# Turned x in pieces on the second queue, plain x in the second group, long and short matmuls alternating by slab

### What does this kernel compute?

```python
for layer in range(DEPTH):                      # DEPTH = 2
    h = rmsnorm(x, g_mix_pre[layer])
    if layer % 2 == 0:
        y = even_mixer(h, w_in_ab[layer // 2], w_out_ab[layer // 2], cos, sin)   # rotary on q and k
    else:
        y = odd_mixer(h, w_in_c[layer // 2], b_f[layer // 2], w_out_c[layer // 2])
    x = x + rmsnorm(y, g_mix_post[layer])
    h = rmsnorm(x, g_mem_pre[layer])
    memn = rmsnorm(mem, g_mem_kv[layer])
    y = memory_cross_attention(h, memn, w_mq[layer], w_mk[layer], w_mv[layer], w_mo[layer])
    x = x + rmsnorm(y, g_mem_post[layer])
    h = rmsnorm(x, g_ffn_pre[layer])
    y = conv_ffn(h, w_up[layer], conv_w[layer], conv_b[layer], w_down[layer])    # u = h @ w_up, gated
    x = x + rmsnorm(y, g_ffn_post[layer])

def rmsnorm(x, g):
    return x * lax.rsqrt(jnp.mean(x * x, axis=-1, keepdims=True) + RMS_EPS) * g
```

### What was edited?

The turned x is stored so that each slab's piece is one block, and its pieces are issued by ScalarE, on its own queue, the first slab's tile by tile and each later one a step or two ahead of its use. The plain x, rotary tables and identity are issued by ScalarE late in the first group or at the start of the second; masks and taps are issued by SyncE behind the second group's weights. Each of four chunks of x has its own semaphore, and the squares, the angles, sine and cosine and the first group's `qk_evac` are done inside the second group (steps 0, 1, 2, 4; 0; 3; 5), and its transposes at step 7 instead of step 3. In `slab_turned` even slabs run the eight long matmuls and then the eight short ones, odd slabs the other way round.

```diff
@@ SyncE
             sp.dma_start(raw[:, 0, 0, :], w_in_ab[0][0:P, 0:N]).then_inc(first_w[0], 16)
-            sp.dma_start(x_t[:, 0, :], x_turned[:, 0, :]).then_inc(x_turned_landed[0], 16)
...
-                    if L == 0:
-                        at = slice(SLAB_KT * s, SLAB_KT * (s + 1))
-                        sp.dma_start(x_t[:, at, :], x_turned[:, at, :]).then_inc(x_turned_landed[s + 1], 16)
                     slab(qkv + s, (qkv + s) % RING, w_in[s * SLAB_KT * P:(s + 1) * SLAB_KT * P, 0:N])
-                    if L == 0 and s >= GS - D_GROUPS:
-                        c = slice((s - GS + D_GROUPS) * N, (s - GS + D_GROUPS + 1) * N)
-                        sp.dma_start(x_sb[:, :, c], x[0, :, c].rearrange("(h p) n -> p h n", p=P)).then_inc(x_landed, 16)
...
+                if L:
+                    load_tables()
                 groups(qkv + GS, w_in, [N], GS)
+                if L == 0:
+                    load_tables()
@@ ScalarE
+            def load_x_turned(s):
+                act.dma_start(x_t[:, SLAB_KT * s:SLAB_KT * (s + 1), :], x_turned[s]).then_inc(x_turned_landed[s + 1], 16)
+            def load_x(c):
+                cols = slice(c * N, (c + 1) * N)
+                act.dma_start(x_sb[:, :, cols], x[0, :, cols].rearrange("(h p) n -> p h n", p=P)).then_inc(x_landed[c], 16)
...
                 if sub == SUBS[0]:
-                    first_hi(2)
-                    split(n + 3, (n + 3) % RING)
-                    first_hi(3)
+                    for s in (2, 3):
+                        load_x_turned(s + 1)
+                        split(n + s, (n + s) % RING)
+                        first_hi(s)
...
                 for s in range(2, GS):
+                    if sub == SUBS[0] and s + 3 < GS:
+                        load_x_turned(s + 3)
+                    if sub == SUBS[0] and s == 4:
+                        load_rope()
+                    if sub == SUBS[0] and s >= 5:
+                        load_x(s - 5)
                     split(n + s + 2, (n + s + 2) % RING)
                     if sub == SUBS[0]:
                         if s + 2 < GS:
                             first_hi(s + 2)
...
+                def first_group(n):
+                    for s in range(GS):
+                        if s == 0:
+                            load_x(3)
+                        if s in (0, 1, 2, 4):
+                            x_squares(mix, (0, 1, 2, 4).index(s))
+                        if s == 3:
+                            act.wait_ge(sem("angles"), 1)
+                            act.activation(sin_t[:], ang[:, 4], ACT.Sin).then_inc(sem("tables"), 1)
...
+                        if s == 5:
+                            qk_evac(0, 0)
...
+                        ahead(n + s, s)
+                    qk_store(0)
@@ VectorE
+                def first_group(n):
+                    for s in range(GS):
+                        if s == 0:
+                            angles()
+                        if s == 5:
+                            qk_evac(0, 0)
+                        ahead(n + s, s)
+                    qk_store(0)
@@ TensorE
+                if (k0 // SLAB_KT) % 2 == 0:
+                    wide()
+                    last = narrow()
+                else:
+                    narrow()
+                    last = wide()
                 last.then_inc(slab_used, 1)
...
-                qk_group(1, 1, n + GS)
+                qk_group(1, 1, n + GS, 3 if L else GS - 1)
@@ host
+    x = x.reshape(P, GS, SLAB_KT, SEQ).transpose(1, 0, 2, 3)
```

More of the change, by code:

```diff
@@ L205, in build @@
         m_turned_landed = [sem(f"m_turned_landed_{m}") for m in range(KT // SLAB_KT)]
-        x_landed = sem("x_landed")
+        x_landed = [sem(f"x_landed_{c}") for c in range(D_GROUPS)]
         ident_landed = sem("ident_landed")
@@ L370, in _ @@
                         sp.dma_start(raw[:, 0, 1, :], w_in[P:2 * P, 0:N]).then_inc(raw_landed[0], 16)
-                        sp.dma_start(x_t[:, 1, :], x_turned[:, 1, :]).then_inc(x_turned_landed[1], 16)
                         continue
-                    if L == 0:
-                        at = slice(SLAB_KT * s, SLAB_KT * (s + 1))
-                        sp.dma_start(x_t[:, at, :], x_turned[:, at, :]).then_inc(x_turned_landed[s + 1], 16)
                     slab(qkv + s, (qkv + s) % RING, w_in[s * SLAB_KT * P:(s + 1) * SLAB_KT * P, 0:N])
-                    if L == 0 and s >= GS - D_GROUPS:
-                        c = slice((s - GS + D_GROUPS) * N, (s - GS + D_GROUPS + 1) * N)
-                        sp.dma_start(x_sb[:, :, c], x[0, :, c].rearrange("(h p) n -> p h n", p=P)).then_inc(x_landed, 16)
[L380 to L384, removed]
                 if L:
@@ L388, in _, with load_tables @@
                 small = LS(L, "tables_landed")
-                sp.dma_start(masks[:, 0, :], causal_mask).then_inc(small, 16)
-                sp.dma_start(masks[:, 1, :], dilated_mask).then_inc(small, 16)
-                sp.dma_start(convT[:].rearrange("p t c -> p (t c)"), conv[L]).then_inc(small, 16)
+                def load_tables():
+                    sp.dma_start(masks[:, 0, :], causal_mask).then_inc(small, 16)
+                    sp.dma_start(masks[:, 1, :], dilated_mask).then_inc(small, 16)
+                    sp.dma_start(convT[:].rearrange("p t c -> p (t c)"), conv[L]).then_inc(small, 16)
+                if L:
+                    load_tables()
                 groups(qkv + GS, w_in, [N], GS)
+                if L == 0:
+                    load_tables()
                 pair = 2 * GS
@@ L454, in ahead, with load_rope @@
                 split(n + AHEAD, (n + AHEAD) % RING if s is None else (s + AHEAD) % RING)
+            def load_x_turned(s):
[3 more added lines that the diff above has]
+                act.dma_start(x_sb[:, :, cols], x[0, :, cols].rearrange("(h p) n -> p h n", p=P)).then_inc(x_landed[c], 16)
+            def load_rope():
+                act.dma_start(ident[:], identity).then_inc(ident_landed, 16)
+                with nc.allow_non_contiguous_dma(reason="positions, once"):
+                    act.dma_start(pos_i[:], positions[0].rearrange("(h p) -> p h", p=P)).then_inc(angles_landed, 16)
+                act.dma_start(invf[:], inv_freq).then_inc(angles_landed, 16)
             def first_hi(s):
@@ L486, in x_squares @@
                 if sub == SUBS[0]:
-                    act.wait_ge(x_landed, 16 * D_GROUPS)
+                    act.wait_ge(x_landed[c], 16)
                 for h in range(HALF):
@@ L502, in start @@
             def start(sub, n):
-                split(n + 2, (n + 2) % RING)
                 if sub == SUBS[0]:
-                    first_hi(2)
-                    split(n + 3, (n + 3) % RING)
-                    first_hi(3)
+                    for s in (2, 3):
+                        load_x_turned(s + 1)
+                        split(n + s, (n + s) % RING)
+                        first_hi(s)
                 else:
+                    split(n + 2, (n + 2) % RING)
                     norm_hi(sub, 2)
@@ L523, in start @@
                         x_squares(sub, s - 2)
[L524 to L527, removed]
+                    if s in (GS - 2, GS - 1) and sub[0] != "ffn" and sub != SUBS[0]:
                         gain_chunk(sub, s - (GS - 2))
@@ L568, in _ @@
                     act.dma_start(gT[:].rearrange("p a l k -> p (a l k)"), gains).then_inc(gains_landed, 16)
+                    for kt in range(SLAB_KT):
+                        act.dma_start(x_t[:, kt, :], x_turned[0, :, kt, :]).then_inc(x_turned_landed[kt], 16)
+                    load_x_turned(1)
                     act.wait_ge(zeros_set, 1)
@@ L579, in _ @@
                     act.activation(a_hi[:, 1, :], x_t[:, 1, :], ACT.Copy, scale=gain(SUBS[0], 1)).then_inc(first_a[0], 1)
+                    load_x_turned(2)
                     split(1, 1)
@@ L610, in qk_group @@
                         ahead(n + s, s)
+                def first_group(n):
[7 more added lines that the diff above has]
+                            act.activation(sin_t[:], ang[:, 4], ACT.Sin).then_inc(sem("tables"), 1)
+                            act.activation(cos_t[:], ang[:, 5], ACT.Sin, bias=half_pi[:], scale=-1.0)\
+                                .then_inc(sem("tables"), 1)
+                        if s == 5:
+                            qk_evac(0, 0)
+                        if s >= GS - 2:
+                            gain_chunk(mix, s - (GS - 2))
+                        ahead(n + s, s)
+                    qk_store(0)
                 if L == 0:
-                    act.wait_ge(sem("angles"), 1)
-                    act.activation(sin_t[:], ang[:, 4], ACT.Sin).then_inc(sem("tables"), 1)
-                    act.activation(cos_t[:], ang[:, 5], ACT.Sin, bias=half_pi[:], scale=-1.0).then_inc(sem("tables"), 1)
-                qk_group(1, 1, n + GS)
+                    first_group(n + GS)
+                else:
+                    qk_group(1, 1, n + GS)
```

(27 more changed lines are left out.)

### What does the profiler show before the change?

The page is one execution under the profiler, slowest core; times in us unless marked ns, Lnnn a source line. Parts: engine busy times, 40 slices in busy tenths (PEclk is TensorE's granted clock), DMA queues, the critical chain, the costliest instruction groups (busy, mean ns, idle before and its releaser), DMA issues.

```text
span 2488.9 us, 34830 instructions
## 1 busy us (share of the span) xinstructions
PE 2466.0 (99%) x12412; PEld 2091.5 (84%) x12412; DVE 1557.7 (63%) x2165; ACT 1271.9 (51%) x1825; POOL 30.1 (1%) x87
## 2 busy tenths in 40 slices
PE   8999999999999999999999999999999999999998
PEld 6888888888888888888888888888888888888887
DVE  5555665667767677544564456566777776775444
ACT  5445554665555555443454455556655555554443
POOL 0000000000000000000000000000000000000000
PEclk9999999999999999999999999999999999999999
DMA  8557545556666656666566664555566566666565
GB/s 266 185 181 242 168 155 175 175 173 187 185 194 185 194 178 186 216 199 197 181 201 186 189 199 133 165 173 178 170 186 197 176 191 187 192 184 213 190 192 168
DMA packets 244817, 466.23 MB, mean 187 GB/s; under 512 B 17264, under 2 KB 18544, under 8 KB 244720
## 3 DMA queue, kind: packets, MB, share of 16 engines
q1 hardware_dynamic: 237728, 452.30, 58.2%
q10 hardware_dynamic: 6992, 12.65, 1.6%
HBM read 462.79 MB, written 2.10 MB: 187 GB/s over the span
## 4 chain that ended last, share of the span: by engine, by line
PE 95%; DVE 2%; DMA 1%; ACT 1%; issue 0%; SPq 0%; POOL 0%; DVEq 0%; POOLq 0%; ACTq 0%
PE acc L1475 18%; PE acc L1477 18%; PE acc L1476 18%; PE acc L1494 12%; PE aux L1494 6%; PE acc L1498 6%; PE tp L1494 6%; PE aux L1498 3%; PE tp L1498 3%; DVE w_lo L898 1%; PE tp L1676 1%; PE tp L1506 1%; PE acc L1701 1%; ACT w_hi L443 0%; DMA g_post<-in_g_mem_post 0%
## 5 line engine op out<-in xcount | busy, mean ns | idle before, releaser
L898 DVE TENSOR_TENSOR w_lo<-raw,w_hi 128x1024 fp32r<-128x1024 f32 x847 | 1022.2, 1222 | 690.2 <-ACT w_hi L443 689.0
L443 ACT ACTIVATE w_hi<-raw 128x1024 fp32r<-128x1024 f32 x847 | 868.8, 1055 | 459.0 <-PE acc L1477 385.9
L1475 PE MATMUL acc<-w_hi,a_hl 128*128 128x512 f32 x1212 | 480.7, 397 | 11.9 <-DVE a_hl L926 8.8
L1477 PE MATMUL acc<-w_hi,a_hl 128*128 128x512 f32 x1212 | 474.2, 391 | 0.0
L1476 PE MATMUL acc<-w_lo,a_hl 128*128 128x512 f32 x1212 | 473.2, 390 | 0.0
L1494 PE MATMUL acc<-a_hl,w_hi 128*128 128x512 f32 x1344 | 420.4, 394 | 0.0
L1475 PEld LDWEIGHTS acc<-w_hi,a_hl 128*128 128x128 f32 x1212 | 228.5, 189 | 59.4 <-DVE w_lo L898 13.7
L1475 PE MATMUL acc<-w_hi,hid_hi 128*128 128x512 f32 x704 | 274.1, 389 | 0.0
L1476 PE MATMUL acc<-w_lo,hid_hi 128*128 128x512 f32 x704 | 273.9, 389 | 0.0
L1477 PE MATMUL acc<-w_hi,hid_lo 128*128 128x512 f32 x704 | 273.9, 389 | 0.0
L1477 PEld LDWEIGHTS acc<-w_hi,a_hl 128*128 128x128 f32 x1212 | 228.2, 188 | 48.6
(11 more groups left out here) (200 smaller groups left out, 2103.4 us busy)
## 6 DMA issues: line engine op xcount, KB each, us to landing
raw<-in_w_up SPq DMA_DIRECT2D x352, 512.0 KB, 3.9
raw<-in_w_down SPq DMA_DIRECT2D x176, 512.0 KB, 4.7
raw<-in_w_in_c SPq DMA_DIRECT2D x96, 512.0 KB, 4.3
raw<-in_w_in_ab SPq DMA_DIRECT2D x95, 512.0 KB, 4.2
raw<-in_w_out_ab SPq DMA_DIRECT2D x32, 512.0 KB, 4.7
raw<-in_w_out_c SPq DMA_DIRECT2D x32, 512.0 KB, 4.6
raw<-in_w_mk SPq DMA_DIRECT2D x16, 512.0 KB, 3.9
raw<-in_w_mq SPq DMA_DIRECT2D x16, 512.0 KB, 4.0
```

What stands on the lines that cost most here:

```text
L443: act.activation(w_hi[:, s], raw[:, s], ACT.Copy).then_inc(hi_ready, 1)
L898: dve.tensor_tensor(w_lo[:, s], raw[:, s], w_hi[:, s].bitcast(F32), ALU.subtract).then_inc(lo_ready, 1)
L1475: pe.matmul(o, hi[:, kt, rows], w_hi[:, slot, j, :], start=(kt == 0), stop=False)
L1477: return pe.matmul(o, lo[:, kt, rows], w_hi[:, slot, j, :], start=False, stop=(kt == kts - 1))
```

### How long did it take before?

| what | value |
|---|---|
| median of three runs | 2491.16 us |
| the profiled execution's own time | 2490.7 us |
| its span in the trace | 2488.9 us |
| TensorE busy | 2466.0 us, 99% of the span |
| VectorE busy | 1557.7 us, 63% |
| ScalarE busy | 1271.9 us, 51% |
| moved by DMA | 466.23 MB, mean 187 GB/s |
| chain that ended last: TensorE, VectorE, DMA, ScalarE | 95%, 2%, 1%, 1% |

### What was predicted before the run?

The prediction took TensorE, busy 99%, to set the end and transfers to bound the first 40 us. It summed 2491 less 9, less 3, plus 0 to 1, to about 2479 us, range 2467 to 2486.

### Faster or slower?

The edit saved 0.61% of the run time.

The changed kernel takes 2476.25 us (median of 4 runs, 2475.77 to 2476.66), against 2491.55 us for the kernel before beside it (2491.07 to 2492.9): 15.3 us less, a ratio of 0.9939 with a 95% interval of 0.9923 to 0.9954.

A forecast was written before the change was run, and what follows sets the result against it.

The forecast's parts named there:

- 9 us for the start: First group: of about 12 us lost from 10 to 40 us, the prediction counted 9 us as won.
- 3 for the matmul order: w_up slabs: 0.01 us gained for each of 352 slabs, entered as about 3 us.
- 0 to 1 of loss in the second group: Second group: x transfer, squares and rotary work share ScalarE and VectorE with the splits; charged 0 to 1 us.
- The lost time at the start: From 10 to 40 us only 82 matmuls ran where 138 would have fitted at the later pace; about 12 us lost.
- In the first 40 us the transfers bound it: Start: transfers set the pace; taking out 2.1 MB of plain x and small tables saves over 5 us of transfer.
- ScalarE as the new limit: First group: ScalarE issues turned x a step or two ahead, a like load took 4.2 us; waits of a us or so.
- The rival that each piece would hold the splits back: Start: turned x lands after 8.8 us, six slabs take some 4 us longer, near 2503 us; slower by over 0.2%: 0.05.
- Long and short matmuls: w_up slab: 2.79 us against 2.60 for twelve full-length matmuls; excess from length changes or short matmuls, left undecided; about 3 us gained.

### Why was the prediction right in size and half wrong in cause?

**The size and the range.** The prediction said 2479 us, 2467 to 2486; measured were 2476.25 us, 15.3 us less than before where 12 were forecast. It summed 9 us for the start, 3 for the matmul order and 0 to 1 of loss in the second group. By the traces the first slab of `w_up`, the feed-forward weights, began 10.3 us earlier and the part of the span behind it took 3.7 us less. In the second group nothing was lost: from 10 to 40 us TensorE was never idle, and 0.7 us of a lead of 11.0 went only later, in a wait shortly ahead of that slab. That the 9 came out near is in part luck: the moving of the squares, angles and first evacuation, which the prediction entered as a charge of 0 to 1 us, made most of this gain.

**The lost time at the start: right.** The prediction read 82 matmuls from 10 to 40 us where 138 would fit, a loss of about 12 us. After the change 137 ran there, at a granted clock of 1.00 where it had been 0.83 and 0.66. (A matmul across the edge of a window counts in both; at 0.227 us from one to the next, 132 fit in 30 us.)

**The step that failed: "In the first 40 us the transfers bound it", with the gain put down to plain x (2.1 MB) and the small tables leaving that stretch.** With the loads of plain x alone put back into the first group the changed kernel took 2478.1 us, only 1.9 us more. The main cause was the order of work in the programs of VectorE and ScalarE. Before, VectorE came to the rotary angles ahead of the seventh slab's split and waited 5.74 us for a small table at the end of the load queue; it could split no slab meanwhile, SyncE waited 8.0 us for a free slot of the ring of four, and TensorE idled for 5.18 us and then ran some 4 us at half pace. With the angles, squares and first evacuation alone moved into the second group, and every load left where it was, the kernel before came down from 2490.86 to 2484.26 us, 6.6 us less; in the one execution traced, the fastest of ten, its first w_up slab began 7.3 us earlier, 7.3 of the 10.3. With the angles alone put back into the changed kernel it took 2484.24 us, 8.0 more, and TensorE idled for 5.18 us again. A DMA share of 1.05 at 393 GB/s was true of the stretch from 10 to 20 us, but a full queue is not yet the bound: the longest wait ended on VectorE, and VectorE's own on a table of 8 KB. The waits named it before the change was made. One thing is not shown: the table itself stood in the queue behind plain x, and no run took x out and left the angles early and the table in SyncE's queue. By an estimate, the table landed at 28.76 us behind 2.1 MB, which are 5.4 us at 0.39 MB a us; without them it might have come near 23.4, and VectorE had come to it at 23.0. So the prediction's way might have removed much of this wait too; the runs show that it was not needed.

The Trainium skill (TensorE: Matmul & The Clock Gate, Architectural detail) calls the queues of ScalarE and VectorE strictly first in, first out. The trace agrees: behind the waiting conversion of the positions VectorE ran nothing for 5.74 us, though the slab it was to split next had been rounded by ScalarE at 24.4 us.

**The remaining 3 us of the start go with the moved loads.** With turned x back on SyncE's queue the changed kernel took 2479.65 us, 3.4 more (2.1 by the start of its first w_up slab), and the wait ahead of the second slab, 3.6 us before the change and none after, was 3.2 us again. Plain x put back delays that start by 0.9 us. Differences of 1 to 3 us lie inside the interval of these comparisons, so the two parts are argued from single traces; the wait itself is plain there.

The Trainium skill (DMA: Bandwidth & Descriptors, Issuing engines are not separate DMA queues) says that loads issued by several engines run on the same DMA engines and that only issue time is saved. The summed rate agrees, 385 to 406 GB/s from 7 to 13 us with two queues and 393 from 10 to 20 us with one; yet the order in which things land changed, and with it the wait ahead of the second slab.

**ScalarE as the new limit: too small a worry and in the wrong place.** The prediction took 4.2 us for a piece of turned x to land and expected waits of about a us. The pieces took 5.1 us, and ScalarE waited 0.8, 0.6, 1.1 and 1.3 us for them, but only the first delayed TensorE: its first product came at 6.15 us instead of 5.22. The first slab's products ended 1.8 us later; the other 0.9 us is TensorE at half pace up to 9.9 us instead of 7.0. The rival that each piece would hold the splits back, for 2503 us, did not come.

**Long and short matmuls: the size right, the reading behind it wrong.** The prediction took 0.01 us for each of 352 slabs, which is 3.5 us and not the 3 that it entered, and left open whether changes between long matmuls (512 columns) and short ones (256) or the short ones themselves cost the excess. The part of the span behind the first w_up slab shrank by 3.7 us, and with four changes a slab instead of one it grew by 7.6. So the changes cost something, about 7 to 11 ns each. But the excess was not the 0.19 us a slab that the prediction read: of the 414 matmuls in 90 us 32 are transposes of 128 columns. The long ones followed 0.227 us apart, so twelve take 2.72 us of a slab's 2.79, and the excess is 0.07. By an estimate from these paces, two changes of about 10 ns make 0.02 of it, and the eight short matmuls, 0.12 us apart where half of 0.227 would be 0.113, make the other 0.05.

### What carries over to other kernels?

Where engines work through their programs in order, look at each instruction that waits for late data and ask what stands behind it: here a small table at the end of a load queue stopped a whole pipeline, and moving its consumer and the work beside it gave 6.6 us with every load in its old place, while with that work moved the place of 2.1 MB of x made 1.9 us, which the times do not tell apart from nothing. A full DMA share tells that the queue is busy, not that it ends the wait; follow the wait to its last releaser, engine by engine. When such work is moved, spread it: with the angles late but the squares still in one block ahead of a split, TensorE stood for 2.6 us in a new stall.

### What did the runs show of the hardware?

A long matmul is slower just after short ones. In the w_up slabs of the kernel after, pairs of long matmuls start 0.47, then 0.46, then 0.45 us apart, and pairs of short ones settle at 0.24 (timeline: start and length of each pair):

```profile
699.92 0.63 PE L1540 MATMUL acc<-a_hl,w_hi 128*128 128x512 f32 x2
700.39 0.62 PE L1540 MATMUL tp<-a_hl,w_hi 128*128 128x512 f32 x2
700.85 0.62 PE L1540 MATMUL acc<-a_hl,w_hi 128*128 128x512 f32 x2
701.31 0.62 PE L1540 MATMUL tp<-a_hl,w_hi 128*128 128x512 f32 x2
701.76 0.62 PE L1540 MATMUL acc<-a_hl,w_hi 128*128 128x512 f32 x2
702.21 0.61 PE L1540 MATMUL aux<-a_hl,w_hi 128*128 128x512 f32 x2
...
704.04 0.40 PE L1548 MATMUL acc<-a_hl,w_lo 128*128 128x256 f32 x2
704.28 0.40 PE L1548 MATMUL aux<-a_hl,w_lo 128*128 128x256 f32 x2
```

Longer runs of one length therefore gain on the long side. What in the chip makes a long matmul slower there was not tested.

At the very start the pace of TensorE differs between kernels more than the change explains. The first products of the kernel after follow 0.43 us apart up to 9.70 us and 0.23 from 10.03 on; in the kernel before they reach 0.23 at 7.03 us; in the run with plain x put back, which began at 5.79 us, they start 0.31 us apart and then 0.23 to 0.24. This is the clock. The first clock record of these traces, a granted clock of 1.00 (2.4 GHz), comes at 9.92, 6.98 and 5.59 us: in the first two just where the pace changes, in the third ahead of its first product. Before it there is no record, and the 1.00 that the window from 0 to 10 us shows is no measurement there. By the pace TensorE was at its lower level (1.2 GHz) until then. Why the rise came at such different times stays open, and it is one more reason to settle nothing at the start by a single us.
